# Differential attention's rotary embedding: the half swap moves from ScalarE partition copies to a TensorE product with a rotation matrix

**Profile.** How to read it: one execution, slowest core, us unless ns; L and a number is a source line. 1 busy time by engine, 2 the same in 40 slices (tenths; PEclk the granted TensorE clock), 3 DMA queues, 4 the chain that set the end, 5 groups by cost and what they waited for, 6 DMA issues and landing times.

```text
span 3209.0 us, 58678 instructions
## 1 busy us (share of the span) xinstructions
PE 3040.7 (95%) x24216; PEld 2791.4 (87%) x24216; DVE 1135.4 (35%) x1881; ACT 1159.3 (36%) x1958; POOL 1352.3 (42%) x648
## 2 busy tenths in 40 slices
PE   7998998999899999989889999999999999899998
PEld 7986588987578999989479789998999988789997
DVE  1535742444743111062761542103212064541103
ACT  4333733233733222164733342223322144342222
POOL 5434045433133445444036255444545445155443
PEclk9999999999999999999989999999999999999999
DMA  5211013212012222223013122322222332122221
GB/s 193 73 67 53 1 66 119 73 47 73 14 53 81 98 98 98 98 79 103 8 53 125 60 79 94 102 99 85 91 93 97 102 117 92 40 79 96 100 99 59
DMA packets 71916, 261.13 MB, mean 81 GB/s; under 512 B 8000, under 2 KB 8512, under 8 KB 70752
## 3 DMA queue, kind: packets, MB, share of 16 engines
q1 hardware_dynamic: 69728, 249.77, 23.3%
q10 hardware_dynamic: 2048, 9.38, 0.8%
HBM read 257.02 MB, written 2.10 MB: 81 GB/s over the span
## 4 chain that ended last, share of the span: by engine, by line
PE 87%; DVE 9%; ACT 2%; issue 1%; DMA 0%; POOL 0%; ACTq 0%; DVEq 0%; POOLq 0%
PE bank L524 26%; PE bank L506 16%; PE bank L510 16%; PE bank L508 16%; PE bank L663 1%; PE bank L829 1%; PE bank L861 1%; PE bank L845 1%; PE bank L1058 1%; DVE small L2182 1%; PE bank L1049 1%; DVE h L2054 1%; PE bank L714 1%; DVE s L1759 1%; DVE tb L1813 1%
## 5 line engine op out<-in xcount | busy, mean ns | idle before, releaser
L392 POOL TENSOR_TENSOR wl<-raw,wh 128x1024 fp32r<-128x1024 f32 x464 | 1152.6, 2498 | 1756.3 <-ACT wh L1163 1756.3
L1163 ACT CAST wh<-raw 128x1024 fp32r<-128x1024 f32 x464 | 472.3, 1047 | 967.9 <-PE bank L510 748.6
L506 PE MATMUL bank<-xh,wh 128*128 128x256 f32 x3168 | 636.1, 282 | 2.1 <-ACT tb L1566 2.1
L508 PE MATMUL bank<-xl,wh 128*128 128x256 f32 x3168 | 622.9, 278 | 0.0
L510 PE MATMUL bank<-xh,wl 128*128 128x256 f32 x3168 | 622.5, 278 | 0.0
L506 PEld LDWEIGHTS bank<-xh,wh 128*128 128x128 f32 x3168 | 482.5, 189 | 17.3 <-issue 16.0
L508 PEld LDWEIGHTS bank<-xl,wh 128*128 128x128 f32 x3168 | 482.1, 189 | 0.0
L510 PEld LDWEIGHTS bank<-xh,wl 128*128 128x128 f32 x3168 | 481.5, 189 | 0.0
L524 PE MATMUL bank<-xh,wh 128*128 128x256 f32 x1952 | 391.4, 282 | 53.9 <-ACT xh L1224 36.8
L524 PE MATMUL bank<-xh,wl 128*128 128x256 f32 x1952 | 388.7, 281 | 0.0
L524 PEld LDWEIGHTS bank<-xh,wh 128*128 128x128 f32 x1952 | 302.8, 193 | 65.0 <-issue 64.3
(11 more groups left out here) (340 smaller groups left out, 3813.9 us busy)
## 6 DMA issues: line engine op xcount, KB each, us to landing
raw<-in_slabs SPq DMA_DIRECT2D x464, 512.0 KB, 3.3
h<-in_x_t SPq DMA_DIRECT2D x8, 256.0 KB, 5.3
w1v<-in_w ACTq DMA_DIRECT2D x2, 1024.0 KB, 4.8
side<-in_pp_w ACTq DMA_DIRECT2D x2, 1024.0 KB, 5.2
out<-h SPq DMA_DIRECT2D x8, 256.0 KB, 2.0
side<-in_w SPq DMA_DIRECT2D x1, 1024.0 KB, 12.2
vt<-in_p_t ACTq DMA_DIRECT2D x2, 512.0 KB, 6.5
side<-in_w ACTq DMA_DIRECT2D x1, 1024.0 KB, 7.2
```

What stands on the lines that cost most here:

```text
L392: nc.gpsimd.tensor_tensor(wl[:, n % RING, :], raw[:, n % RING, :], wh[:, n % RING, :], A.subtract).then_inc(w_low, 1)
L506: nc.tensor.matmul(dst[:, c], high_l, high_r[:, c], start=first and n == 0, stop=False)
L508: nc.tensor.matmul(dst[:, c], high_l, low_r[:, c], start=False, stop=False)
L1163: nc.scalar.copy(wh[:, slot, :], raw[:, slot, :]).then_inc(w_high, 1)
```

**Timings so far.**

| what | value |
|---|---|
| median of 3 runs | 3213.76 us (3210.82 to 3215.75) |
| profiled execution, its own time | 3210.82 us |
| profiled execution, span | 3209.0 us |
| TensorE (PE) busy | 3040.7 us, 95% |
| ScalarE (ACT) busy | 1159.3 us, 36% |
| VectorE (DVE) busy | 1135.4 us, 35% |
| GpSimd (POOL) busy | 1352.3 us, 42% |
| mean granted TensorE clock | 0.974 |
| chain that ended last, TensorE's share | 87% |

**Reference program.**

```python
def rope(x, cos, sin):
    half = x.shape[-1] // 2
    xf = x.astype(jnp.float32)
    x1, x2 = xf[..., :half], xf[..., half:]
    return jnp.concatenate([x1 * cos - x2 * sin, x2 * cos + x1 * sin], axis=-1).astype(x.dtype)
...
    H, dk = DA_HEADS, DA_HEAD_DIM          # 8, 64
    q, k, v = jnp.split(x @ w_qkv, 3, axis=-1)
    q = q.reshape(B, S, H, 2, dk)
    k = k.reshape(B, S, H, 2, dk)
    v = v.reshape(B, S, H, 2 * dk)
    c5, s5 = cos[:, :, None, None, :], sin[:, :, None, None, :]
    q = rope(q, c5, s5)
    k = rope(k, c5, s5)
```

**Modification.** The two chunks of each pair are first multiplied by the sine table (VectorE, bank to `turning`) and by the cosine table (VectorE, bank to `dq` or `dk`). TensorE then multiplies `turning` by a 128x128 matrix of 0, 1 and -1 that swaps the halves of each group of 64, in fp32, into a spare bank (4 to 7, for the last pair 0 and 1), and VectorE adds that bank to `dq` or `dk`. The two rotations of a pair are issued at the fifth of the eight steps of the next pair, those of the last pair in the third quarter of the first values part. The 32-partition copies of ScalarE are gone. The matrix comes by one more DMA, into the place of the matrix that the first block used. The function `rotate` that the diff adds has no caller. The sine table has the same value in both halves of a group, so that it may be applied before the swap. The hunks that only pass the new input through are left out below.

```diff
...
     "pg": dict(slab=8, prod=4, took=4, gates=1, r=KC, sq=KC, s2=KC - 2),
     "ffn_in": dict(slab=2 * NF, prod=NF, took=NF, hh=NF, hv=NF, hl=NF),
     "ffn_out": dict(slab=NF, prod=NF - TAIL + 4, took=4, r=KC // 2, sq=KC // 2, s2=KC - 2, s1=1, e2=1),
-    "da_project": dict(slab=24, prod=16, took=2, rin=16, rcp=16, roped=16),
+    "da_project": dict(slab=24, prod=16, took=2, rin=32, rot=16, roped=16),
     "da_prep": dict(dp_v=3, dp_a=3, dp_p=1),
     "da": dict(qk=24, ex=64, mx=24, pn=32, tr=32, pt=32, pv=8, oe=8),
     "da_norm": dict(gst=8, gsq=8, gvar=1, gact=1, grs=1, gbc=8, gused=8),
...
                     with pe.Fori(0, pairs // 2) as i:
                         two(i)
 
-            def token_major(slab, ticket, banks, act_h, act_l, tiles, w, split_base):
+            def token_major(slab, ticket, banks, act_h, act_l, tiles, w, split_base, between=lambda s: None):
 
                 pe.wait_ge(took_a, ticket)
                 pe.wait_ge(took_v, ticket)
                 for s in range(4):
+                    between(s)
                     pe.wait_ge(w_low, slab + s + 1)
                     n = (slab + s) % RING
                     steps = [(2 * s, False), (2 * s, True), (2 * s + 1, False), (2 * s + 1, True)]
...
                     nc.tensor.matmul(bank[2 + j % 2][:], spread_m[:, j * P:(j + 1) * P], s1[0:16, :],
                                      start=True, stop=True).then_inc(S["gbc"], 1)
 
+            def rotate(st, chunks):
+
+                for j, ap in enumerate(chunks):
+                    if j >= 2:
+                        pe.wait_ge(S["roped"], st["roped"] + j - 1)
+                    nc.tensor.matmul(bank[j % 2][:], rot_m, ap, start=True, stop=True).then_inc(S["rot"], 1)
+
             def transposes(st, unit, src, dst_tiles, tiles):
 
                 for t in tiles:
...
                 pe.wait_ge(took_a, st["took"])
                 pe.wait_ge(took_v, st["took"])
 
+                def rotate_pair(j):
+                    pe.wait_ge(block2_in, 16 * 3)
+                    for o in range(2):
+                        pe.wait_ge(S["rin"], st["rin"] + 4 * j + 2 * o + 2)
+                        if j >= 2:
+                            pe.wait_ge(S["roped"], st["roped"] + 2 * (j - 2) + o + 1)
+                        nc.tensor.matmul(bank[o if j == KC - 1 else 4 + 2 * (j % 2) + o][:], rot_m, turning(j, o),
+                                         start=True, stop=True).then_inc(S["rot"], 1)
+
                 for j in range(KC):
                     pe.wait_ge(w_low, st["slab"] + 2 * j + 2)
                     if j >= 2:
-                        pe.wait_ge(S["rin"], st["rin"] + 2 * (j - 2) + 2)
-                        pe.wait_ge(S["rcp"], st["rcp"] + 2 * (j - 2) + 2)
-
-                    steps = (lambda k: pe.wait_ge(S["xh"], st["xh"] - KC + k + 1),
-                             lambda k: pe.wait_ge(S["xl"], st["xl"] - KC + k + 1)) if j == 0 else ()
+                        pe.wait_ge(S["rin"], st["rin"] + 4 * (j - 2) + 4)
+
+                    if j == 0:
+                        steps = (lambda k: pe.wait_ge(S["xh"], st["xh"] - KC + k + 1),
+                                 lambda k: pe.wait_ge(S["xl"], st["xl"] - KC + k + 1))
+                    else:
+                        steps = (lambda k: rotate_pair(j - 1) if k == 4 else None,)
                     pair(st["slab"] + 2 * j, j % 2, xh, xl, T, *steps).then_inc(prod, 1)
-                token_major(st["slab"] + 16, st["took"], 4, xh, xl, TT, T, None)
-                pe.wait_ge(S["rin"], st["rin"] + 16)
-                pe.wait_ge(S["rcp"], st["rcp"] + 16)
+                pe.wait_ge(S["roped"], st["roped"] + 14)
+                token_major(st["slab"] + 16, st["took"], 4, xh, xl, TT, T, None,
+                            lambda s: rotate_pair(KC - 1) if s == 2 else None)
+                pe.wait_ge(S["roped"], st["roped"] + 16)
                 token_major(st["slab"] + 20, st["took"], 0, xh, xl, TT, T, None)
 
             def da(st):
...
             does = dict(rms=rms, ln=rms, front=front, nsa=nsa, w_out=w_out, pg=pg, ffn_in=ffn_in, ffn_out=ffn_out,
                         da_project=da_project, da=da, xa_project=xa_project,
                         xa=xa, pool=pool_mix, xa_rest=xa_rest,
-                        da_norm=lambda st: (pe.wait_ge(S["oe"], st["oe"]), pe.wait_ge(block2_in, 16 * 2),
-                                            group_stats(st, NH, "e128", dspr)))
+                        da_norm=lambda st: (pe.wait_ge(S["oe"], st["oe"]), group_stats(st, NH, "e128", dspr)))
             for st in stages:
                 if st["kind"] in does:
                     does[st["kind"]](st)
...
                 if (st["kind"], st["layer"], st["which"]) == ("ln", 0, 0):
                     act.dma_start(dpos[:], positions.broadcast_to([P, T])).then_inc(block2_in, 16)
                     act.dma_start(dspr[:], spread).then_inc(block2_in, 16)
+                    act.dma_start(rot_m, rot2).then_inc(block2_in, 16)
                 if st["kind"] == "ln":
                     nc.scalar.activation(sg[:, 0, :], b_mean, F.Square).then_inc(S["act_stat"], 1)
                 if st["before"] == "ffn_out":
...
                 nc.scalar.activation(drop[:, 0, :], tb[:, 1, :], F.Sin).then_inc(S["dp_a"], 1)
 
             def da_project(st):
-                def swapped(j, o):
-
-                    if j >= 2:
-                        act.wait_ge(S["roped"], st["roped"] + 2 * (j - 2) + (1 if o else 2))
-                    b, scale = bank[2 * (j % 2) + o], 0.125 if 2 * j + o < KC else 1.0
-                    for q in range(0, P, 64):
-                        nc.scalar.activation(turning(j, o)[q:q + 32, :], b[q + 32:q + 64, :], F.Copy, scale=-scale)
-                        last = nc.scalar.activation(turning(j, o)[q + 32:q + 64, :], b[q:q + 32, :], F.Copy, scale=scale)
-                    last.then_inc(S["rcp"], 1)
-
-                act.wait_ge(S["dp_a"], st["dp_a"] - 1)
                 for j in range(KC):
                     act.wait_ge(prod, st["prod"] + j + 1)
                     high(st["slab"] + 2 * j + RING)
                     high(st["slab"] + 2 * j + RING + 1)
-                    swapped(j, 1)
-                    act.wait_ge(S["rin"], st["rin"] + 2 * j + 1)
-                    swapped(j, 0)
                 for half in range(2):
                     copy_tiles(st["slab"] + 16 + 4 * half, st["prod"] + 8 + 4 * half, 4 - 4 * half, TT,
                                dv[:, :, 512 * half:512 * half + 512], T)
...
                 V.tensor_tensor(lam[:, 0:2], par(COL2, "lam_q", 0, 2), par(COL2, "lam_k", 0, 2), A.mult
                                 ).then_inc(S["dp_v"], 1)
                 step(V.tensor_scalar(par(COL2, "subln"), par(COL2, "subln"), 1.0 - LAM_INIT, None, A.mult))
-                dve.wait_ge(block2_in, 16 * 2)
+                dve.wait_ge(block2_in, 16 * 3)
                 ang, k, r = sg[:, 0, :], sg[:, 1, :], tb[:, 0, :]
                 step(V.tensor_copy(ang, dpos[:]))
                 step(V.tensor_scalar(ang, ang, par(COL2, "inv"), None, A.mult))
...
                 dve.wait_ge(S["dp_a"], st["dp_a"] + 2)
 
             def da_project(st):
-                def home(c):
-                    return (dq if c < KC else dk)[:, c % KC, :]
-
-                def cosine(j, o):
-                    c = 2 * j + o
-                    V.scalar_tensor_tensor(out=home(c), in0=bank[2 * (j % 2) + o][:], scalar=0.125 if c < KC else 1.0,
-                                           in1=drop[:, 0, :], op0=A.mult, op1=A.mult).then_inc(S["rin"], 1)
-
-                def roped(j, o):
-                    c = 2 * j + o
-                    step(V.tensor_tensor(turning(j, o), turning(j, o), drop[:, 1, :], A.mult))
-                    dve.wait_ge(S["rin"], st["rin"] + 2 * j + 1 + o)
-                    V.tensor_tensor(home(c), home(c), turning(j, o), A.add).then_inc(S["roped"], 1)
+                def roped(j):
+                    for o in range(2):
+                        c = 2 * j + o
+                        dst = (dq if c < KC else dk)[:, c % KC, :]
+                        dve.wait_ge(S["rot"], st["rot"] + c + 1)
+                        V.tensor_tensor(dst, dst, bank[o if j == KC - 1 else 4 + 2 * (j % 2) + o][:], A.add
+                                        ).then_inc(S["roped"], 1)
 
                 for j in range(KC):
+                    if j:
+                        roped(j - 1)
                     dve.wait_ge(prod, st["prod"] + j + 1)
-                    cosine(j, 0)
-                    dve.wait_ge(S["rcp"], st["rcp"] + 2 * j + 1)
-                    cosine(j, 1)
-                    roped(j, 1)
-                    dve.wait_ge(S["rcp"], st["rcp"] + 2 * j + 2)
-                    roped(j, 0)
+                    for o in range(2):
+                        c, b = 2 * j + o, bank[2 * (j % 2) + o][:]
+                        scale = 0.125 if c < KC else 1.0
```

(12 more changed lines are left out.)

**Estimate beforehand.** TensorE, busy without a gap, was taken to bound the projection: + 14.6 us rotations + 2.6 us new wait - 2.1 us old wait = + 15.1 us, giving 3229 us, range 3222 to 3235 us.

**Effect.** Change in run time: +0.79%.

| what | before | after |
|---|---|---|
| median of 12 runs | 3215.68 us (3208.94 to 3228.28) | 3243.98 us (3226.41 to 3258.41) |
| profiled execution, span | 3209.0 us | 3246.9 us |
| second pair of the projection to the first matmul of the attention | 1401.23 to 1525.62: 124.39 us | 1406.36 to 1548.17: 141.81 us |

The changed kernel is 0.8% slower: ratio 1.0079, 95% interval 1.0056 to 1.01. The forecast was 3229 us (3222 to 3235). The spread of both kernels was larger than in the first three runs of the kernel before: 19 and 32 us.

A forecast was written before the change was run, and what follows sets the result against it.

The forecast's parts named there:

- The price of a rotation: TensorE's stream in the projection: 16 added fp32 rotations cost 0.86 to 0.95 us each, 13.8 to 15.2, say 14.6 us.
- the opposing case: Rotations overlap with neighbours: about 0.45 us each, 7 us in all; waits nil or 2 us gained; about 3219 us; same 0.05.
- The exchanged wait: At the second pair, TensorE waits 2.6 us for VectorE's products, replacing its 2.06 us wait before the third pair.
- all else keeps its time: Elsewhere nothing added to the sum: later pairs have slack, the ends of the values parts are as before.

**Why the prediction was half right: the stage was sized, the rest of the kernel was not.**

The change slows the kernel because it puts 16 fp32 matmuls of 128x512 onto TensorE, the one engine without slack, and takes from it only a single wait of 2.06 us; what ScalarE is spared (37 us of busy time) lay off the path. Between the second pair of the projection and the first matmul of the attention, where the change acts, the kernel before takes 124.39 us and the changed one 141.81 us (124.40 and 141.18 us in a second profile of each): 17 us. The measured medians lie 28 us apart. The other 11 us are not in the stage. Outside it TensorE ran the same code at one of two speeds in different executions, about 14 us apart for one feed-forward stage; that this makes the 11 us fits in size but is not shown, and neither is that the change causes them.

The forecast was 3229 us, made of 15.1 us for this stage and nothing for the rest. Point by point:

**The price of a rotation: right.** A rotation is one fp32 matmul of 128x512. It was read off two of them in the first block as 0.86 to 0.95 us, 13.8 to 15.2 us in all, and 14.6 went into the sum. It is 0.86 us, 13.7 us in all; the 0.45 us each of the opposing case, in which rotations overlap with their neighbours, did not come. Two marks show it: from the start of a pair of rotations to the start of the second ordinary pair of matmuls behind it 1.94 us pass, of which the first ordinary pair takes 0.23 us; and the kernel before, with 16 such matmuls added that read ready operands and feed nobody, where a pair cost 1.72 us. That kernel's stage grew by 13.7 us net: the price of the matmuls, less 1.5 us of a wait for ScalarE that they swallowed, and 1.3 us for slower matmuls behind the last pair. With the rotations taken out of the changed kernel the stage fell from 141.8 to 128.5 us. The Trainium skill, "FP8 and Floating Point Precision", section "TensorE Precision Notes", says that true FP32 makes 4 passes through the array; the traces agree roughly, with 0.86 us for 512 columns beside 2 x 0.113 us for two fp32r matmuls of 256, 3.8 times as much.

**The exchanged wait: right in kind, 1.6 us too small.** The forecast was that the first rotations stand so early that TensorE waits for VectorE's first four products, 2.6 us, in place of the 2.06 us for ScalarE's copy. TensorE waited 2.25 and 0.78 us, 3.0 us, 0.4 more than forecast. What the forecast lacked is the clock behind the wait: the granted clock of the 11 us around was 0.84 instead of 1.00, with rotations of up to 1061 ns instead of 592, part of it at 1.2 GHz, which cost another 1.2 us. The whole came to 4.2 us. With this one pair issued three steps later there was no wait, the granted clock stayed at 1.00 and the pair cost 1.71 us like the others. And with the rotations left out, but the wait kept, TensorE waited 3.40 us and the granted clock behind it was 0.51 over 5 us. So the fall needs no fp32 matmul, and without the wait it did not come. The Trainium skill, "TensorE: Matmul & The Clock Gate", section "What's actually happening", calls the throttled clock the default that activity releases; the order of events here, the wait first and the low clock behind it, fits. The kernel before had a wait of 2.06 us at its third pair in both profiles and no fall of the clock behind it, so a wait of this length does not always bring one.

**Missing from the sum: a small loss behind the last rotations.** Behind the last pair, in the part of the projection that makes the values, TensorE issued 257 matmuls of 128x256 in 30 us, beside 267 in the kernel before: they follow each other at 118 instead of 113 ns, 1.3 us over the 288 that follow. This came every time: in both profiles of the changed kernel and in the kernel before with the 16 matmuls added, the pitch (the time from one matmul's start to the next) went from 113 to 118 ns at the last pair, and in the four profiles without that pair it stayed at 113 ns there.

The stage's sum by the rows: 13.7 + 4.2 + 1.3 - 2.1 = 17.1 us, beside 17.4 and 16.8 measured. (In the first profile the matmuls between the first and the second pair of rotations went at 118 ns too, another 0.4 us.) With this sum the forecast would have been 3231 us, inside the range that was given.

**The step that failed: that all else keeps its time.** The forecast put everything outside this stage at nothing, without a reason. The measured median was 28 us up, outside the range. The profile of the changed kernel was 37.9 us longer than the one before, and 20.5 us of that lie outside the stage: 5.1 us ahead of it (1.2 us in the second profile of the changed kernel), about 14 us in one feed-forward stage long behind it. In that stage TensorE was busy without a gap at a granted clock of 1.00 in both kernels, with the same code, and yet issued 851 matmuls in 100 us instead of 885. The same stream thus went at two pitches, 113 and 118 ns, at full clock. Each feed-forward stage of 3168 matmuls that runs at the longer one costs about 14 us. The rotations don't fix it for these stages: in a second profile of the unaltered changed kernel all four of these stages went at 113 ns and the span was 3229.6 us, and the changed kernel with its rotations left out had one such stage at 118 ns. The kernel before, unaltered, has both pitches too: in a stretch between the third and the fourth of these stages it issued 257 matmuls in 30 us in one profile and 267 in the other. It spread over 3205.67 to 3248.11 us in later runs, though neither of its two profiles has a whole feed-forward stage at 118 ns. What does choose the pitch was shown in part. Two fp32 matmuls put into the middle of each feed-forward stage changed the pitch from 118 to 113 ns right behind them in two stages and left it at 113 in the other two. So the pitch can change where the stream meets another kind of matmul; inside a feed-forward stage without such a pair it never did, in 28 stages of seven profiles. Why one or the other is taken stays open.

The same two kernels were timed at a ratio of 1.0079 (1.0056 to 1.01) and in a later comparison at 1.0031 (1.0008 to 1.0054). The measure least touched by the pitch is the fastest of many runs: 3226.41 beside 3208.94 us in the first timing, 3226.46 beside 3211.16 us in the second, 17.5 and 15.3 us, near the stage's own 17 us. The medians stray from that to both sides. In the first timing they lie 28 us apart, 11 more, which is of the size of one feed-forward stage at the longer pitch in most runs of the changed kernel; the profile that was taken there had one. In the later comparison they lie 3.9 us apart, 13 less, since the kernel before took 3229.03 us there instead of 3215.68. That the pitch makes these shifts is argued from its size and from single profiles. Whether the change alters how often a stage takes the longer pitch stays open: two profiles of the changed kernel and two of the kernel before are too few, and the two timings disagree. The range, 13 us wide, was too narrow for a reason that could not be read off one profile: the three runs known beforehand lay within 4.9 us, 3210.82 to 3215.75, and 35 later runs of the same kernel within 37 us.

**What to carry to other kernels.**

Work moved onto the engine that never idles costs its full length, whatever the other engine is spared; read its price from the same instruction in the same stream, start to start, rather than from its recorded duration (here two records of 592 ns, which overlap, for 0.86 us). Put a dependent matmul where its operand is ready, since a wait of 2.0 to 3.4 us here was followed three times by another microsecond or more of lowered clock, while the wait of 2.06 us in the kernel before was not, in either profile. And before a whole-kernel time is put down to a change of half a per cent, count the matmuls per 100 us in stages that the change doesn't touch.

**What the runs showed of the hardware that was not expected.**

- TensorE, busy without a gap at granted clock 1.00, issues 128x256 fp32r matmuls with a new weight load each at one of two pitches, 885 or 851 in 100 us. A pitch held for whole feed-forward stages of more than 3000 matmuls, and the same stretch of the unaltered kernel before had one pitch in one profile and the other in the next.
- It changed where two fp32 matmuls stood in the stream (118 to 113 ns, twice). With the first pair of rotations moved to a later step, all seven pairs within the query and key part left it at 118 ns, where it had been before them. In the values part the last pair was followed by 118 ns in all four profiles that have it, in three of which it had been 113.
- VectorE's addition of two tiles of 128x512 in SBUF took 0.69 us in the kernel before, where GpSimd idled beside 14 of the 16, and 2.2 us (median; 1.4 to 2.9 us) with the rotations left out, where GpSimd was at work for most of each. With one operand in PSUM it took 0.69 us also while GpSimd worked. Nobody waited for the slow ones.
